# Routing four tiles of a PEER layer side by side in a one-core streaming kernel, with ScalarE copying the query products

**Profile.** The page is one execution under the profiler, slowest core; times in us unless marked ns, Lnnn a source line. Parts: engine busy times, 40 slices in busy tenths (PEclk is TensorE's granted clock), DMA queues, the critical chain, the costliest instruction groups (busy, mean ns, idle before and its releaser), DMA issues.

```text
span 4347.7 us, 37668 instructions
## 1 busy us (share of the span) xinstructions
PE 3388.4 (78%) x11336; PEld 1770.1 (41%) x11336; DVE 2540.8 (58%) x5796; ACT 1085.9 (25%) x2819; POOL 2426.3 (56%) x2237
## 2 busy tenths in 40 slices
PE   6897877737877767898798678787879779779765
PEld 1343764335543433343465234443535225225322
DVE  0132644357678856655687477665666756765753
ACT  1122334211211114412232244441121121121111
POOL 0000310006667656667777676566677777777774
PEclk9898987868988888999999899998999999999998
DMA  9322221038888799999999999899999999999997
GB/s 354 143 102 100 102 71 44 29 137 309 279 293 288 268 348 382 389 396 390 395 382 364 373 377 340 324 337 395 355 349 409 385 403 409 408 389 409 407 335 286
DMA packets 400795, 1332.22 MB, mean 306 GB/s; under 512 B 53572, under 2 KB 57748, under 8 KB 398551
## 3 DMA queue, kind: packets, MB, share of 16 engines
q0 software_dynamic: 309808, 1127.00, 68.4%
q1 hardware_dynamic: 87720, 181.21, 11.4%
q10 hardware_dynamic: 3072, 21.66, 1.3%
HBM read 1287.71 MB, written 46.35 MB: 307 GB/s over the span
## 4 chain that ended last, share of the span: by engine, by line
PE 23%; POOL 22%; DMA 13%; DVE 11%; issue 9%; ACT 2%; SPq 0%; DVEq 0%; ACTq 0%; POOLq 0%
PE PS L1982 13%; POOL vbuf L1870 11%; POOL ubuf L1867 10%; DMA ubuf<-in_peer_u,idx 7%; PE PS L1646 4%; DVE ubuf L2025 3%; PE PS L2282 2%; DMA sh<-pre_scratch 1%; PE PS L1376 1%; DMA ckeys<-rest_scratch 1%; PE PS L1312 1%; DVE scr L1786 1%; DVE scr L1790 1%; DMA scr<-in_peer_keys 1%; DMA xt<-in_x_prompt 1%
## 5 line engine op out<-in xcount | busy, mean ns | idle before, releaser
L1982 PE MATMUL PS<-vbuf,diag 128*128 128x512 f32 x3920 | 1964.4, 642 | 551.2 <-ACT diag L1941 549.4
L2025 DVE SCALAR_TENSOR_TENSOR ubuf<-ubuf,h2e 128x1024 f32<-128x1024 f32 x1056 | 1289.3, 1223 | 856.2 <-DMA ubuf<-in_peer_u,idx 799.8
L1870 POOL DMA_INDIRECT vbuf<-in_peer_v,idx x1024 | 1149.2, 1122 | 595.1 <-PE PS L1982 335.6
L1982 PEld LDWEIGHTS PS<-vbuf,diag 128*128 128x128 f32 x3920 | 756.7, 204 | 1524.7 <-ACT diag L1941 770.9
L1867 POOL DMA_INDIRECT ubuf<-in_peer_u,idx x1024 | 1119.0, 1093 | 423.6 <-issue 303.6
L1947 ACT ACTIVATE acts<-dots 128x2 f32<-128x2 f32 x528 | 107.1, 203 | 2099.4 <-DVE ubuf L2025 2098.9
L1941 ACT ACTIVATE diag<-ident,coef 128x128 f32<-128x128 f32 x980 | 335.2, 386 | 2.1 <-PE PS L1982 1.5
L1646 PEld LDWEIGHTS PS<-h2T,wq 128*128 128x128 f32 x2304 | 285.5, 193 | 80.7 <-issue 73.6
L1646 PE MATMUL PS<-h2T,wq 128*128 128x128 f32 x2304 | 287.9, 277 | 5.4 <-ACT h2T L1595 5.4
L405 PE MATMUL PS<-w_in_sb,hT 128*128 128x512 f32 (+1 forms) x640 | 252.5, 553 | 4.0 <-DVE hT L426 2.8
L2282 PE MATMUL PS<-wst,hT 128*128 128x512 f32 x448 | 210.0, 601 | 0.0
(11 more groups left out here) (404 smaller groups left out, 3262.1 us busy)
## 6 DMA issues: line engine op xcount, KB each, us to landing
wada<-in_w_ada SPq DMA_DIRECT2D x12, 2048.0 KB, 18.9
wq<-in_peer_wq SPq DMA_DIRECT2D x8, 2048.0 KB, 20.0
ubuf<-in_peer_u,idx POOLq DMA_INDIRECT x1024, 7.4
vbuf<-in_peer_v,idx POOLq DMA_INDIRECT x1024, 7.3
w_in_sb<-in_w_in ACTq DMA_DIRECT2D x8, 1796.0 KB, 10.0
wst<-in_w_in SPq DMA_DIRECT2D x7, 2048.0 KB, 18.9
sh<-pre_scratch SPq DMA_DIRECT2D x15, 768.0 KB, 5.6
sh<-pre_scratch SPq DMA_DIRECT2D x36, 256.0 KB, 8.4
```

What stands on the lines that cost most here:

```text
L1870: pool.indirect_dma_start(out=g["vbuf"][:, c % RV_, :], out_offset=None, in_=d["peer_v"][0], in_offset=bass.IndirectOffsetOnAxis(ap=at, ax ...
L1982: last = pe.matmul(PS[:, h, :], g["diag"][:, (at - 1) % DIAGS, :], g["vbuf"][:, c % RV_, h * 512:(h + 1) * 512], start=(n == 0), stop=(n = ...
L2025: dve.scalar_tensor_tensor(g["ubuf"][:, c % RU, :], g["ubuf"][:, c % RU, :], 1.0, g["h2e"][:, t % 2, :], ALU.mult, ALU.mult, accum_out=g[" ...
```

**Old kernel.**

| what | us |
|---|---|
| median of 3 runs | 4353.21 (4349.65 to 4360.52) |
| the profiled execution | 4349.45 |
| its span | 4347.7 |
| PE busy | 3388.4 (78%) |
| DVE busy | 2540.8 (58%) |
| POOL busy | 2426.3 (56%) |
| ACT busy | 1085.9 (25%) |

**Reference program.**

```python
qh = (xb @ w_q).reshape(PEER_BLOCK, PEER_HEADS, 2, PEER_HALF)        # 1024 -> 8 heads x 2 x 128
sc = jnp.einsum('thpd,hpnd->thpn', qh, sub_keys)                     # 128 keys for each half
s1, i1 = lax.top_k(sc[:, :, 0], PEER_TOPK)                           # 16 best keys of each half
s2, i2 = lax.top_k(sc[:, :, 1], PEER_TOPK)
cand_s = (s1[..., :, None] + s2[..., None, :])                       # 16 x 16 pairs for each head
...
top_s, pos = lax.top_k(cand_s, PEER_TOPK)                            # 16 best pairs
gate = jax.nn.softmax(top_s, axis=-1)
u = jnp.take(u_tab, eidx, axis=0)                                    # 128 rows of 1024 a token
act = jax.nn.gelu(jnp.einsum('thkd,td->thk', u, xb), approximate=False)
vv = jnp.take(v_tab, eidx, axis=0)                                   # 128 more rows
return jnp.einsum('thk,thkd->td', gate * act, vv)
```

**Patch.** The routings of tiles 1 to 4 get 54 slots each and begin 31.5 slots after each other: slots 0 to 54, 31.5 to 85.5, 63 to 117, 94.5 to 148.5. `gate_ready` of tile 4 has its place at slot 142.6 (before 140.1). Projection, DeltaNet, attention and the routing of tile 5 begin 2 slots later. The copies of query products go from DVE to ACT, at the same places. Where routings overlap, a tile's first copy of scores waits until the tile before has done its last index sum (`e_sum`) and so left `scr`; the square of L1586 is written to `h2T` instead of `scr`, and waits for the query products of the tile before. The finish of a tile on DVE goes from slots 2, 3, 5 to 4.5, 5.5, 6.5. The first 9 slots of a tile are never DVE's, which gives slots 257, 261, 385 and 513 back to PE.

```diff
-ROUTE_END = 144
-PROJECT_AT, DELTA_AT, ATTEND_AT, ROUTE_AT = 143, 290, 425, 602
-EVERY = ((ROUTE_END, DELTA_AT, 4), (DELTA_AT, ATTEND_AT, 8), (ATTEND_AT, ROUTE_AT, 8))
+ROUTE_STEP, ROUTE_LONG = 31.5, 54
+PROJECT_AT, DELTA_AT, ATTEND_AT, ROUTE_AT = 145, 292, 427, 604
+EVERY = ((PROJECT_AT, DELTA_AT, 4), (DELTA_AT, ATTEND_AT, 8), (ATTEND_AT, ROUTE_AT, 8))
...
-    return any(a <= c < b and c % every == 1 for a, b, every in EVERY)
+    return c % NSLOT > 2 * LAG and any(a <= c < b and c % every == 1 for a, b, every in EVERY)
...
-        some(act, r["e_sum"], 2 * q)
+        some(act, r["q_psum"], 4 * q)
         some(act, r["rstd"], q)
-        sc_row = self.sc[:, 0:DC, :].rearrange("p n c -> p (n c)")
-        act.activation(sc_row, self.h2r[:, :], ACT.Square, accum_out=self.ssr[:, :]).then_inc(r["square"], 1)
+        square = self.h2T[:, :, :].rearrange("p k c -> p (k c)")
+        act.activation(square, self.h2r[:, :], ACT.Square, accum_out=self.ssr[:, :]).then_inc(r["square"], 1)
...
         for b in range(4):
+            yield at(33 + 10 * b)
+            act.wait_ge(r["q_psum"], 4 * q + b + 1)
+            some(act, r["sc_psum"], 4 * q + b - 1)
+            act.activation(self.qhT[:, b % 2, :, :], PS[:, self.QBANK[b % 2], :].rearrange("p (k c) -> p k c", c=P), ACT.Copy).then_inc(r["q_sb"], 1)
             yield at(38 + 10 * b)
+            if b == 0:
+                some(act, r["e_sum"], 2 * q)
             act.wait_ge(r["sc_psum"], 4 * q + b + 1)
...
-        def queries():
-            for b in range(4):
-                yield at(33 + 10 * b)
-                dve.wait_ge(r["q_psum"], 4 * q + b + 1)
-                some(dve, r["sc_psum"], 4 * q + b - 1)
-                dve.tensor_copy(self.qhT[:, b % 2, :, :], PS[:, self.QBANK[b % 2], :].rearrange("p (k c) -> p k c", c=P)).then_inc(r["q_sb"], 1)
...
-            yield 2
+            yield LAG + 0.5
...
-                yield 3
+                yield LAG + 1.5
...
-            yield 5
+            yield LAG + 2.5
...
-        stage(0, lambda m: Router(nc, g, d, m, 0, [(0, -NSLOT, 0)] + [(t, part * (t - 1), part * t) for t in range(1, FRONT)]))
+        stage(0, lambda m: Router(nc, g, d, m, 0, [(0, -NSLOT, 0)] + [(t, ROUTE_STEP * (t - 1), ROUTE_STEP * (t - 1) + ROUTE_LONG) for t in range(1, FRONT)]))
```

More of the change, by code:

```diff
@@ L1709, in best_keys @@
             last.then_inc(r["i2"], 1)
-        def queries():
-            for b in range(4):
-                yield at(33 + 10 * b)
-                dve.wait_ge(r["q_psum"], 4 * q + b + 1)
-                some(dve, r["sc_psum"], 4 * q + b - 1)
-                dve.tensor_copy(self.qhT[:, b % 2, :, :], PS[:, self.QBANK[b % 2], :].rearrange("p (k c) -> p k c", c=P)).then_inc(r["q_sb"], 1)
-        copies = queries()
-        p = next(copies)
-        yield p
-        next(copies)
-        yield at(43)
-        next(copies)
         for b in range(4):
             yield from best_keys(b)
-            if b < 2:
-                yield at(53 + 10 * b)
-                next(copies, None)
         vv = v[:, :, :].rearrange("p (h two) k -> p h two k", two=2)
@@ L2836, in stream @@
         e, entered = Experts(nc, g, d, m), m.sem("entered")
-        part, stages = ROUTE_END / (FRONT - 1), []
+        stages = []
         def stage(place, make):
```

**Estimate beforehand.** Some 181 us were lost to four serial routings, PE-full and DVE-full stretches each leaving the other engine half idle. Section -62, shift -3 and finish -1 sum to -66 us: 4287 us from the runs' median, range 4262 to 4330.

**Effect.** The kernel now needs 1.7% less time.

The changed kernel takes **4277.0 us** (median of 8 runs, 4262.6 to 4282.9); the kernel before, in runs beside it, 4349.5 us (8 runs, 4343.6 to 4360.5). The ratio is 0.9828 with a 95% interval of 0.9814 to 0.9842: 1.7% faster, some 75 us (the medians differ by 72.5). The forecast was 4287 us with a range of 4262 to 4330. The profiled execution has a span of 4274.7 us, 73.0 less than before.

What follows compares the result with a forecast made beforehand.

Steps and rivals of the forecast that it cites:

- The sum by stretches: Four overlapped routings, costed stretch by stretch from PE, DVE and DMA work: 482.7 us to tile 4's gate, against 542.4.
- The ring's slack, -12 us: In four PE stretches of the routings, v rows in store let engines run ahead: 12 us gained, 0 to 26.
- The coupling, +10 us (0 to +40): In slots 9 to 16.6 of a period, PE and DVE, both full, feed each other: 10 us lost over three overlaps.
- first rival: The rival "full stretches add".
- The copies at nothing: Query product copies moved to ScalarE: 16 x 0.59 = 9.5 us there, hidden, with its waits costed at nothing.
- Tile 0, 0 to 1 us: From PE's last product to the pair stage in tile 0, a copy's difference and one block order saved: 0 to 1 us.
- Two slots later, -3 us (-5 to +3): Projection and later parts start 2 slots later: progress before the waits, but tile 5's routing squeezed from 38 to 36 slots.
- The finish, -1 us (-8 to +6): Tile's finish on DVE moved from slot 2 to 4.5: 0 to 1 us lost per calm tile, 0 to 5 won in busy ones.
- full stretches add: In slots 9 to 16.6 both rings run dry; added loads +40, no ring gain: -20, 4333 us; chance 0.20.
- no gain: The whole is bound by the delays of the loop of dots, diagonals, v buffers and gathers: 4353 us; chance 0.09.
- ScalarE as the hinge: In ScalarE's queue, copies waiting for PE or scr hold gelu and diagonals: +77, 4430 us, slower; chance 0.09.
- Signs to look for: In the new profile's routing section: gate, DMA share, full windows and engine waits expected if the forecast held; its chance 0.62.

Runs made afterwards that it cites:

- 42-slot run: The changed kernel with each routing written over 42 slots instead of 54, still 31.5 slots apart: 4314.3 us, ratio 0.9921 to the kernel before.

**Why the prediction was right, point by point.**

- **The sum by stretches** (482.7 us, then -12 and +10) was the right construction, and 472.0 came out. PE's stretches measured 64.1, 65.0, 63.1 and 65.4 us with 18 or 19 slots, for 63.0. Cut at the places of the forecast (slot times read off between dots), the second period took 33.0 + 26.7 + 30.3 + 14.9 = 104.9 us for 31.3 + 29.3 + 36.4 + 11.5 = 108.5; the first 98.4 for 99.5; the tail 60.4 for 57.7.
- **The ring's slack, -12 us**: cut between dots, the first period, the three on top of each other (104.9, 103.2 and 104.4) and the tail add up to 471.4 us, 11.3 below the sum without the term. It shows in the stretch where PE is alone, 30.3 us for 36.4, with 3.4 of it paid back in the one behind. With seven v buffers the section took 482.4 us, one slot of 2.56 more in each of four PE stretches, as the term prices a buffer; that this is also the 482.7 of the sum without any slack is chance. The runs with seven buffers in both kernels show some 7 us of it as the change's own.
- **The coupling, +10 us (0 to +40)**, is the term of the section that was wrong. It isn't there: PE and DVE are both at 99% or more in 1097 to 1127.9, and the overlap took 26.7 us for 29.3. The two full stretches lie on each other at no cost, and the first rival with them. Had I put it at 0, the section would have been 471.
- **The copies at nothing**: they are worth 5.3 us in the section. I had taken DVE's 16 x 692 ns out of the terms and no price for the waits; the waits of ScalarE for PE are 25.8 us for the query products and 32.5 us for the scores, and within the section DVE waits only 0.3 us for gelus.
- **Tile 0, 0 to 1 us**: it gained 3.3 us. From PE's last score to DVE's last index sum it is 36.4 us after and in the run with the copies alone 36.5, but 39.6 before and 39.7 with the copies back on DVE. I had counted the copy itself; what more DVE's list gains where no copy stands between its blocks I had not. That this is the reason was not tested further.
- **Start**: the first dot is 7.3 us earlier, 4 of them before the routing begins. Kernels with the same code there scatter by as much (tile 0's first product at 886.8 to 895.0 us in the traces), so I put these 4 us down to chance.
- **Two slots later, -3 us (-5 to +3)**: 8 us by the medians, not told from nothing.
- **The finish, -1 us (-8 to +6)**, is the step that failed: it costs 10 to 12 us. The forecast of the time was nearly right, end of the sum at 3541.1 in the clock of before, which less the lead of 91.4 is 3449.7; it ended at 3451.02. What failed is the step "PE's first slot ends at about 3543 ... so the cover is just gone": I gave PE's slot behind the wait 1.72 us, from rows in which PE had been busy. It took 3.5, at a granted clock of 0.50, and POOL stood 2.0 us. The trace of before had the price at the very place: 0.53 over the 3.4 us from 3539.0. The wins of 0 to 5 us in busy tiles aren't there either.
- **The sum**: -70.4 (section), -3.3 (tile 0), about -8 (shift), +11 (finish) and -4 (start) are -74.7, for 73.0 in the traces. I had -62, -3, -1: the error of 12 at the finish was covered by 8 at the section, 3 at tile 0, 5 at the shift and 4 at the start. That the sum came out within 10 us of the median is in part luck, and of these terms the shift and the start are not told from noise.
- **The rivals**: "full stretches add" fell by the windows, "no gain" by the time. (The first rival's -20 is the section's alone; with the -3 and -1 it is -24, 4329 us, which changes nothing.) The third, ScalarE as the hinge, rested on a rule of the Trainium skill ("PSUM — Partial Sum Buffer", Engine vs sequencer instructions: strict FIFO). The trace agrees with the rule at the projection's stop (16.76 us of DVE behind a wait of ScalarE for a load), but in the routings the copies were due late enough: PE's waits for diagonals fell to 41.5 us besides the first.
- **Signs to look for**: gate some 480 us after the first dot (472.0), DMA share 0.93 (0.93), a window with both engines above 90% followed by one with PE alone (yes). PE's waits for diagonals fell (41.5 for 93.6), DVE's wait for query products and that of the finish for PE are gone. ScalarE's waits for PE under 30 us was missed: they are 58.3 us, 25.8 and 32.5. And what the list of signs didn't have came in the finish's place: PE's waits for it, 62.3 us in seven tiles.

**What to carry to other kernels.**

When a stage has a stretch full on one engine and a stretch full on another, lay one unit's first stretch on the other unit's second, and price the overlap by each engine's work: two full engines cost each other nothing here, and the 42-slot run shows that it is the meeting of the stretches, not the distance of the units, that pays. Then look at what was made later to allow it: an engine that comes out of a wait isn't as fast as in rows where it was busy (here TensorE's first slot took 3.5 us for 1.72), so take its price from a restart in the trace and add it before you call a wait covered. Where gathers set the pace, try the split of the buffers between the two tables early: one buffer moved gave 14 us, one taken away cost 91 to 118.

**What the hardware showed that I had not expected.**

- Behind a hole of 7.87 us TensorE ran six matmuls of 128x512 in 5.3 us, 0.88 each, at a granted clock of 0.50, and then went on at 0.43 each and 1.00. Behind holes of 4.30 us at the same place, in two other kernels, it came back at 0.53 and 0.54.
- SP needed 14.43 us to issue one load of 128 rows of x when the loads of weights and taps stood before it, and 0.33 us for another of the three. Its row among all instructions on the buffer (count, min/median/max ns):

```profile
L2130 SPq DMA_DIRECT2D xt<-in_x_prompt x3: 328/649/14434, 1440.6 to 1475.4; - x3
```

  The DMA share stayed at 0.81 or more while the engine that needed the rows stood still.
- DVE and PE run side by side at 30.76 and 30.89 of 30.90 us, with POOL at 25.11: nothing in this trace shows a price for it. A 128x128 product follows the last after 0.11 us there and where PE is alone (1127.9 to 1162), and a dot takes 1.22 us in both.
